# Memory value blocks take the key blocks' weight slots early, old conv rows turn in three pieces, and VectorE evicts the first turned rows

### What is the reference?

```python
def _memory_kv(mem, g_mem, w_mem_kv):
    B, N, _ = mem.shape
    kv = (_rmsnorm(mem, g_mem) @ w_mem_kv).reshape(B, N, 2, N_XA_HEADS, XA_HEAD_DIM)
    return kv[:, :, 0], kv[:, :, 1]

def _layer(x, pos, s_ret, conv_buf, mem_k, mem_v, g_mix, w_in, ...):
    h = _rmsnorm(x, g_mix)
    proj = h @ w_in
    q, k, v, g, glu_in, q_xa, gate_logits = jnp.split(proj, SPLITS, axis=-1)
    # retention over chunks of 128 tokens with rotary q and k
    # conv branch: ext = concat([conv_buf, a * sigmoid(gt)]), depthwise conv of width 31,
    #              LayerNorm, silu, @ w_conv_out
    # cross-attention of q_xa into the 256 memory tokens
    merged = gates[:, :, 0] * ret_out + gates[:, :, 1] * conv_out + gates[:, :, 2] * xa_out
    x = x + merged @ w_out
    h2 = _rmsnorm(x, g_ffn)
    x = x + jnp.square(jax.nn.relu(h2 @ w_up)) @ w_down
    return x, s_new.astype(x.dtype), buf_new
```

### Which lines change?

- Slots: block number `i` takes slot `i % 4` up to number 5, and `(i - 2) % 4` from number 6 on. So the value blocks `kv` 2 and 3 (numbers 6 and 7) follow `kv` 0 and 1 in slots 0 and 1, and `q` and `k` (8 and 9) follow the gate blocks in slots 2 and 3.
- GpSimd asks for `kv` 2 and 3 in its turn for group 3, no longer in that for group 5; `q` and `k` are still asked for in group 5. The products with `kv` 2 and 3 move from behind conv group 7 to behind conv group 6, on TensorE, ScalarE and VectorE.
- Second tile: two of the four banks of `X9` are turned between gate groups 0 and 1, the other two after gate group 1, and `X1` after gate group 2, right ahead of conv group 0. ScalarE evicts in the same order.
- First tile's start: VectorE evicts the turned rows instead of ScalarE.

```diff
     def slot_of(b):
-        return WI[b] % NW
+        i = WI[b]
+        return i % NW if i < 6 else (i - 2) % NW
+
+    SLOT = [slot_of(b) for b in WB]
+    SLOT_BEFORE = [max((k for k in range(i) if SLOT[k] == SLOT[i]), default=None) for i in range(len(WB))]
...
+    def turner(key):
+        return d_norm if key[0:3] == ("p", 0, "h") else a_norm
...
-        def s_conv_turn():
+        def s_conv_old(qs):
 
             pe.wait_ge(x9ld.s, x9ld.at("all"))
             pe.wait_ge(x9z.s, x9z.at())
-            for q in range(4):
+            for q in qs:
                 key = ("s", "X9", q)
...
                         ins = pe.transpose(PSB[b][32 * r:32 * r + 32, C(gi)], X9[:, r, 32 * g:32 * g + 32], ident_b)
                 ins.then_inc(mm.s, mm.hit(*key))
+
+        def s_conv_new():
             key = ("s", "X1")
...
             ring["ids"] = SIX if u else ALL
             glu(0)
+            if u:
+                s_conv_old((0, 1))
             glu(1)
             if u:
-                s_conv_turn()
+                s_conv_old((2, 3))
             for cc in range(8):
                 if cc + 2 < 8:
                     glu(cc + 2)
+                if u and cc == 0:
+                    s_conv_new()
...
-                if u == 0 and cc == 7:
+                if u == 0 and cc == 6:
                     memkv(2)
                     memkv(3)
...
             act.wait_ge(hld[c].s, hld[c].at("all"))
             square(("p", 0, "h", c), merged[:, c, :])
-            if c:
-                turned(("p", 0, "h", c - 1), actT)
-        turned(("p", 0, "h", NC - 1), actT)
...
+        def first_turned(c):
+            key = ("p", 0, "h", c)
+            dve.wait_ge(mm.s, mm.at(key, "T"))
+            dve.tensor_copy(actT[:, :, C(c)], p3(PSB[BANK[key, "T"]])).then_inc(d_norm.s, d_norm.hit(key, "T"))
+
         for c in range(NC):
             scaled(("p", 0, "h", c), merged[:, c, :], rowg)
+            if c:
+                first_turned(c - 1)
+        first_turned(NC - 1)
...
-                b, s = WB[i], i % NW
-                if i >= NW:
-                    pool.wait_ge(mm.s, mm.at(*last_of.get(WB[i - NW], ("kv", 0, 0))))
+                b, s = WB[i], SLOT[i]
+                if SLOT_BEFORE[i] is not None:
+                    pool.wait_ge(mm.s, mm.at(*last_of.get(WB[SLOT_BEFORE[i]], ("kv", 0, 0))))
                 pool.dma_start(out=wbuf[s], in_=wsrc(b), max_dma_last_dim=2048).then_inc(wcast[s].s, wcast[s].hit(b))
...
                 if cc + 2 < 8:
                     tap_matrices(u, cc + 2)
+                if cc == 3 and u == 0:
+                    loads(WP("kv", 3))
                 if cc == 5:
                     loads(WP("q", 0) + 1 if u == 0 else WP("ga", 1) + NW + 1)
```

More of the change, by code:

```diff
@@ L468, in norm_T @@
             x = xs[NI[key] % 2]
-            b, s, v = bank((key, "T"), a_norm, key, "T")
+            b, s, v = bank((key, "T"), turner(key), key, "T")
             if v:
@@ L714, in glu @@
                         if cc == 0 and name == "ga":
-                            pe.wait_ge(a_norm.s, a_norm.at(P + ("h", 4 * hf + 3), "T"))
+                            ev = turner(P + ("h",))
+                            pe.wait_ge(ev.s, ev.at(P + ("h", 4 * hf + 3), "T"))
                         key = P + (name, cc, hf)
@@ L1192, in memkv, with s_conv_old @@
                     act.activation(kvrow[i % 4], PS[BANK["kv", j, c]], AF.Copy).then_inc(a_out.s, a_out.hit("kv", j, c))
+            def s_conv_old(qs):
+                for q in qs:
+                    key = ("s", "X9", q)
+                    act.wait_ge(mm.s, mm.at(*key))
+                    act.activation(ext[:, 8 * q:8 * q + 8, :], p3(PSB[BANK[key]]), AF.Copy).then_inc(a_out.s, a_out.hit(*key))
             gate(0)
+            if u:
+                s_conv_old((0, 1))
             gate(1)
@@ L1209, in scalar_program @@
                     gate(cc + 2)
+                if u and cc == 0:
+                    key = ("s", "X1")
+                    act.wait_ge(mm.s, mm.at(*key))
+                    act.activation(flat(extn), PSB[BANK[key]][:, 0:512], AF.Copy).then_inc(a_out.s, a_out.hit(*key))
                 if u == 0 and cc == 0:
```

### What did one profiled run look like?

The page is one execution under the profiler, slowest core; times in us unless marked ns, Lnnn a source line. Parts: engine busy times, 40 slices in busy tenths (PEclk is TensorE's granted clock), DMA queues, the critical chain, the costliest instruction groups (busy, mean ns, idle before and its releaser), DMA issues.

```text
span 1671.8 us, 28748 instructions; the slowest of 8 cores (1645.2 to 1671.8 us)
## 1 busy us (share of the span) xinstructions
PE 1472.6 (88%) x9526; PEld 756.4 (45%) x9526; DVE 810.7 (48%) x1466; ACT 584.2 (35%) x958; POOL 587.7 (35%) x590
## 2 busy tenths in 40 slices
PE   2898878988996768999979898879889998999998
PEld 1455334444553333444434465444445554444443
DVE  2455475545552343444445355757363425344345
ACT  4222165552431144433444221465634213312112
POOL 2664337563242210011023575457462432000001
PEclk9898989999998979999999999989999999999999
DMA  9564742735696859999996774344608335644332
GB/s 230 94 147 82 130 96 39 151 52 116 143 232 130 181 149 194 174 163 164 167 203 147 164 130 83 62 87 62 100 12 161 53 52 128 112 76 67 60 52 107
DMA packets 168630, 198.59 MB, mean 119 GB/s; under 512 B 7662, under 2 KB 152302, under 8 KB 168314
## 3 DMA queue, kind: packets, MB, share of 16 engines
q0 software_dynamic: 92544, 106.31, 43.4%
q1 hardware_dynamic: 75946, 90.45, 17.9%
HBM read 265.68 MB, written 39.31 MB: 182 GB/s over the span
## 4 chain that ended last, share of the span: by engine, by line
PE 70%; DMA 12%; DVE 6%; issue 5%; ACT 4%; POOL 3%; SPq 0%; DVEq 0%; POOLq 0%; ACTq 0%
PE ps L463 58%; DMA S32s<-sret 4%; DMA wbuf<-w_in 4%; PE ps L740 3%; DMA xin<-xp 2%; DVE td L1705 1%; DMA zc<-scr_z 1%; PE ps L561 1%; DVE td L1747 1%; PE ps L939 1%; PE ps L573 1%; PE ps L974 1%; ACT zp L1264 1%; PE ps L874 1%; ACT v_bf L1272 1%
## 5 line engine op out<-in xcount | busy, mean ns | idle before, releaser
L463 PE MATMUL ps<-actT,wbuf 128*128 128x512 bf16 x2304 | 529.6, 388 | 18.3 <-DMA wbuf<-w_in 10.6
L463 PE MATMUL ps<-wbuf,actT 128*128 128x512 bf16 x1536 | 359.9, 385 | 8.1 <-DVE td L1747 4.2
L463 PEld LDWEIGHTS ps<-actT,wbuf 128*128 128x128 bf16 x2304 | 225.5, 100 | 296.1 <-issue 49.7
L463 PE MATMUL ps<-wbuf,rT 128*128 128x512 bf16 x1024 | 230.4, 382 | 0.1
L463 PEld LDWEIGHTS ps<-wbuf,actT 128*128 128x128 bf16 x1536 | 149.1, 99 | 179.1 <-issue 23.2
L1947 DVE SCALAR_TENSOR_TENSOR rT<-ps,ta 128x512 bf16<-128x512 f32 x128 | 88.5, 691 | 162.5 <-ACT ta L1423 162.3
L2074 POOL TENSOR_TENSOR Ab<-wtab,chant 128x1152 bf16<-128x1152 bf16 x64 | 133.8, 2122 | 52.5 <-PE ps L740 41.6
L463 PEld LDWEIGHTS ps<-wbuf,rT 128*128 128x128 bf16 x1024 | 98.5, 99 | 118.2 <-issue 7.5
L1423 ACT ACTIVATE ta<-ps 128x512 f32<-128x512 f32 x128 | 76.4, 597 | 208.7 <-PE ps L463 207.8
L1967 DVE TENSOR_TENSOR merged<-ps,merged 128x512 f32<-128x512 f32 x128 | 88.0, 690 | 114.4 <-PE ps L463 112.8
L1705 DVE TENSOR_TENSOR td<-ps,cs 128x512 f32<-128x512 f32 x128 | 79.7, 682 | 25.1 <-PE ps L463 19.7
(11 more groups left out here) (236 smaller groups left out, 1913.0 us busy)
## 6 DMA issues: line engine op xcount, KB each, us to landing
wbuf<-w_in POOLq DMA_DIRECT2D x40, 1024.0 KB, 14.9
S32s<-sret SPq DMA_DIRECT2D x32, 512.0 KB, 8.8
srs<-S32s SPq DMA_DIRECT2D x32, 512.0 KB, 7.6
wbuf<-w_up POOLq DMA_DIRECT2D x16, 1024.0 KB, 14.0
wbuf<-w_dn POOLq DMA_DIRECT2D x16, 1024.0 KB, 10.4
xin<-xp SPq DMA_DIRECT2D x24, 512.0 KB, 8.4
Kb<-ck POOLq DMA_DIRECT2D x16, 512.0 KB, 11.3
Vb<-cv POOLq DMA_DIRECT2D x16, 512.0 KB, 12.9
```

The source lines that it names most:

```text
L463: ins = pe.matmul(out, lhsT(kc), rhs(kc), start=kc == 0, stop=kc == 7)
```

### What were the times without the change?

| | |
|---|---|
| median of 3 runs | 1678.91 us (1671.9 to 1750.87) |
| the profiled execution's own time | 1673.32 us |
| its span (slowest core; the eight lie between 1645.2 and 1671.8) | 1671.8 us |
| TensorE busy | 1472.6 us, 88% |
| VectorE / ScalarE / GpSimd busy | 48% / 35% / 35% |
| share of the chain that ended last | TensorE 70%, DMA 12%, VectorE 6% |
| granted TensorE clock, mean of the slowest core | 0.955 |

### Faster or slower?

Faster: a run takes 1.4% less time than it did.

| | before | after |
|---|---|---|
| median of 4 runs | 1676.91 us | 1651.24 us |
| ratio after / before | | 0.986 (95% interval 0.983 to 0.9889) |
| second comparison (before: median of 7, after: of 4) | 1672.48 us | 1654.93 us |
| its ratio | | 0.9889 (0.9872 to 0.9906) |
| the profiled execution's own time | 1673.32 us | 1651.99 us |

So the change saves 18 to 24 us of some 1,675. It was forecast at 16, and the time lies in the range given. Medians are of all executions, while ratios leave out the few slow ones in which the cores of a die showed a lower granted clock, such as 1750.87 us before.

A forecast was written before the change was run, and what follows sets the result against it. TensorE was taken to bound the stages touched, except where weights are late. Savings of 13 us (weight blocks) and 3 us (split transposes) sum to 16 us of 1675, giving 1659 us, range 1650 to 1672.

The forecast's parts named there:

- the weight blocks: End of first tile's conv stage: value blocks asked for at about 120.4 us end most of TensorE's 13.5 us idle; 13 saved.
- the split of the transposes: Second tile's conv stage: 256 transposes in three pieces with gate groups between; 3 to 5 us back, net 3 us.
- meet TensorE near 160 us: End of first tile's conv stage: query block, asked for at about 148.6 us, arrives when wanted; lateness costs perhaps 1 or 2.
- 11.7 us from request to use: First tile: the first block asked for at 148.56 us landed at 160.24; taken as the query block's delay.
- what follows: After the value and query products: rotation, LayerNorm and retention start from them and move along with them; no separate saving.
- 3 to 5 us of the gap back: Second tile's 256 transposes: 5.30 us pass without a visible wait; three pieces with gate groups between recover 3 to 5 us.
- 1 us of a new wait: Second tile: the first sample convolution now waits for the new rows' eviction, costing about 1 us.
- instructions that come too slowly for such short work: Second tile's 256 transposes in one piece: the reading given for 5.30 us without a visible wait.
- The start: First tile's start: the first gate products wait for a weight block until 40.85 us; eviction speed before this changes nothing.

### Why was the prediction right, and where it was off?

The forecast was 1659 us, from 16 us saved: 13 by the weight blocks and 3 by the split of the transposes. The measured saving is 18 to 24 us.

**The main cause is the earlier request of the two value blocks.** TensorE stood idle at the end of the first tile's conv stage (7.05 + 0.44 + 6.00 us on the slowest core) because GpSimd asked for four weight blocks in a row when the first of them was due, and TensorE waited for three of them. With the slots, the earlier request and the earlier products alone, the kernel took 1651.83 us against 1669.58, a ratio of 0.9905 (0.9884 to 0.9927). With VectorE's eviction besides, and no split, it took 1653.91 us against 1672.48 in another comparison, 0.9888 (0.9871 to 0.9904). So this part is worth some 16 to 19 us. With the new slots alone it took 1668.63 us (one execution), and the first query product began where it did before, at 173.7 us in the mean of the cores. So the slots alone are not the cause. The request and the place of the products were always moved together, and no run separates them.

**The size of this term, forecast at 13 us.** The first query product came 13.7 us earlier with this part alone, and 12.4 in the whole change. Part of this agreement is luck, since two errors cancel:

- The waits shrank by less than forecast. The query block was forecast to meet TensorE near 160 us, with 1 or 2 us of lateness at most. Half of the cores wait 3.2 to 5.9 us for it, the others not at all. In the mean of the eight cores the waits for the value and query blocks together fell from 12.0 to 2.4 us, so by 9.6. The forecast had taken 11.7 us from request to use, from a value block on one core, for every core. In fact the query block landed 9.1 to 10.6 us after its request on four cores and 13.9 to 16.6 us after it on the other four.
- The clock was left out. Behind its wait TensorE ran the 32 value products in 9.94 us on the slowest core (9.4 in the mean of the eight), at a granted clock of 0.73; without the wait they take 7.07 us at 1.00. These 2.3 us and the 9.6 us of waits make 11.9 of the 12.4. In the same way 64 query products take 15.96 us behind a wait of 5.55 us (core 7 of the kernel with this part alone) and 13.98 us without one. So a wait for weights mostly cost its own length and then some 1.3 to 3 us of slow products. It was not so everywhere: on three cores of the profiled kernels the query products took 13.97 us behind waits of 2.1, 2.7 and 3.7 us. The Trainium skill, page "TensorE: Matmul & The Clock Gate", Part 1 on the clock gate, tells of two states, 1.2 GHz idle and 2.4 GHz busy. The trace agrees: the clock was 1.00 before the idle 7 us and well below it behind them (0.73).

**Who waits.** In the four profiled kernels with early value blocks, neighbouring cores make 16 pairs. In 15 of them the core that asked for the query block first, counted from its own start, had it 8.6 to 10.6 us later, and the other core 13.9 to 16.6 us later. In the last pair the two asked within 0.1 us of each other, and the blocks took 12.7 and 14.8 us. This looks like two neighbours that compete for the same transfers. No run isolates it, and the traces do not show which core was first in absolute time. But that the query block comes from another weight array than the value blocks is not what made it late: on half of the cores it came sooner than the value block behind the 11.7 us.

**What came on top.** From the first query product to the second tile, the four profiled kernels with early value blocks take 734.8 to 737.2 us in the mean of the cores, and the four without 737.6 to 740.5. The means of the four are 736.2 and 739.5, so about 3.3 us more are saved that the forecast did not have; it had taken what follows to move along unchanged. The 64 query products, faster where no wait stands before them (15.1 against 15.8 us in the mean), make 0.7 of it. TensorE's waits for the samples' state blocks in this stretch are 39.3 to 40.9 us with, and 41.4 to 43.4 without. That is about 2 of the 3.3; why these waits are shorter was not tried.

**The split, forecast at 3 us net: 3 to 5 us of the gap back, less 1 us of a new wait.** TensorE's stretch around the transposes is 2.7 us shorter with the split than without (42.1 against 44.8 us in the mean of the cores), near the forecast, but it is made up otherwise. The gap of 5.30 us amid the 256 transposes went, and with it the slow products behind it: gate group 2 took 9.2 us in the mean instead of 7.07. In exchange a gap of 0.7 to 3.1 us appears on six cores after three of the sample products that follow the new rows' transposes, with a wait of about 1 us for the new rows' eviction before it, and conv group 0 takes 5.2 to 6.5 us on seven of the eight cores instead of 4.11. In the kernel's time little of this is visible: alone the split gave 0.9984 (0.9962 to 1.0006), and taking it out of the whole change moved the ratio from 0.9889 to 0.9888. The mean of the eight cores, which scatters less than the slowest, fell by 1.5 us with the split alone (1657.1 against 1658.5, over 10 and 16 executions), and was 0.8 us shorter with the split in the whole change than without it (1642.8 against 1643.6, over 3 and 4). So this term is more likely 1 us or so than 3, and is not clear of noise.

**Why the gap.** The forecast read it as instructions that come too slowly for such short work. The traces bear this out. In the kernel before, all eight cores stop after the same 43rd transpose of the new rows, for 4.2 to 6.1 us, where the program has no wait. On every core whose records are complete, 11,963 instructions of TensorE (matmuls, weight loads and semaphore waits) began before this gap. In both comparisons' kernels with the split, and with the split alone, the gap comes behind 12,219 instructions: exactly 256 more. The Trainium skill, page "Runtime: NRT & Kernel Launch", section "Instruction fetch mechanics", tells of refills in blocks of 16 KiB, 256 instructions, and calls their cost mostly hidden. The packet size and the 256 instructions agree. Here, with 256 transposes and as many weight loads in about 3 us of work, the cost was not hidden.

**The start, forecast at nothing.** With VectorE's eviction alone the ratio was 1.0014 (0.9998 to 1.0029). The first long run of gate products began at 40.85 us before and at 41.30 after, both times with the arrival of a weight block. The forecast called these the first gate products; 8 others had run before the wait, from 32.76 us. The conclusion is the same.

**The first ratio.** 0.986 in the first comparison and 0.9889 in the second have overlapping intervals. Part of the first lies in the kernel before: its slowest core took 743.2 us for the stretch between the query block and the second tile, where its eight cores take 737.6 in the mean. The mean of the cores fell by 16.5 us, the slowest core by 21.4.

### What carries over to other kernels?

When several weight blocks are asked for in a row and the first is due at once, every one is late: ask for those whose slots come free early in an earlier turn, so that the later ones find no block ahead of them. Size the slack of a request from all cores, not from one: here the same block took 9.1 us on one core and 16.6 us on its neighbour. Count a wait of TensorE as its length plus the slow products that may stand behind it. A gap without a visible wait in a long run of tiny instructions may sit at a count of instructions and not at a piece of work: putting long instructions between them shortened it here, but it came back, exactly 256 instructions further on.

### What did the runs show of the hardware?

- A 1 MB weight block (2 MB read) does not always take the same time. The query block, the first one asked for at about 148 us, landed after 9.1 to 10.6 us on four cores of the kernel after and after 13.9 to 16.6 us on their neighbours. In the kernel before the first value block landed after 8.5 to 12.3 us.
- The eviction of 128x1024 bf16 from PSUM took 1.02 us on ScalarE and 0.68 us on VectorE.
- TensorE stopped 4.2 to 6.1 us in the middle of a run of tiny transposes, behind the same 11,963 instructions on all six cores with complete records, and with another order of the work behind 12,219.
